# A router block that loads its operands in the order of use, picks the top four tile by tile, and issues the first token gather itself

## What was changed

**Loads.** SP's order becomes: `w_out[1]`, sample rows, `modS`, `ln1_g`, `ln1_b`, then `modP`, the prompt rows, and expert 0's gate and up weights. `bgu`, `br` and the eight DMAs of `wr` move to ScalarE's queue, ahead of its square roots. VectorE waits for the prompt rows and `modP` only before the second tile.

**TensorE's order.** Half of the first projection half of tile 1 moves behind the second sample half, and the transposes of `bgu` move behind `out_proj(2)`. The logits of the last tile go to PSUM bank 2.

**Norm.** The reciprocal of the root (`root`) comes after the pass that subtracts the mean.

**Top four.** Each tile is handled by itself, as soon as four of the five tiles have logits, by one maximum instruction, one index instruction, a cast, a comparison and a sum.

**Slots.** The number of chunks comes from an integer shift in place of a comparison with 17 thresholds, and loops over the four choices become single instructions over all of them (layout `[t, k]` in place of `[k, t]`).

**Gather.** The tile `xg` and its semaphore move to the outer scope; POOL issues the first gather in the router block, behind `row_done`.

```diff
@@ block_out_router, sync
-            sp.dma_start(xin[:, 0:NT, :], ...).then_inc(x_in7, 16)
-            sp.dma_start(xin[0:DEC, NT, :], ...).then_inc(x_in7, 16)
             md = G["mod_dram"]
-            sp.dma_start(modP, ...).then_inc(c_in7, 16)
+            sp.dma_start(xin[0:DEC, NT, :], ...).then_inc(c_in7, 16)
             sp.dma_start(modS, ...).then_inc(c_in7, 16)
             for i, n in enumerate(("ln1_g", "ln1_b")):
                 sp.dma_start(ln1[:, i], ...).then_inc(c_in7, 16)
-            for u in range(2):
-                for j in range(4):
-                    sp.dma_start(wr[32 * j:32 * j + 32, u::2], wr_rows[u, j])\
-                        .then_inc(w_in_, 16)
-            sp.dma_start(br[:], ...).then_inc(w_in_, 16)
-            sp.dma_start(bgu, io["moe_bgu"][0]).then_inc(w_in_, 16)
+            sp.dma_start(modP, ...).then_inc(x_in7, 16)
+            sp.dma_start(xin[:, 0:NT, :], ...).then_inc(x_in7, 16)
@@ tensor
             out_proj_sample(0)
-            out_proj_half(1, 0)
+            out_proj_half(1, 0, range(0, KD // 2))
             pe.wait_ge(w_o_in[1], 16)
             out_proj_sample(1).then_inc(o_mm, 1)
+            out_proj_half(1, 0, range(KD // 2, KD))
             out_proj_half(1, 1).then_inc(o_mm, 1)
+            out_proj(2)
             pe.wait_ge(w_in_, 16 * 10)
...
             m.then_inc(b_mm, 1)
-            out_proj(2)
@@ scalar
+            act.dma_start(bgu, io["moe_bgu"][0]).then_inc(w_in_, 16)
+            act.dma_start(br[:], ...).then_inc(w_in_, 16)
+            for u in range(2):
+                for j in range(4):
+                    act.dma_start(wr[32 * j:32 * j + 32, u::2], wr_rows[u, j]).then_inc(w_in_, 16)
@@ gpsimd
             pool.sem_inc(g_cst, 1)
+            pool.wait_ge(h2_st[0], 16 * ((NR + 1) // 2))
+            pool.wait_ge(h2_st[1], 16 * (NR // 2))
+            pool.wait_ge(row_done, 1)
+            g.indirect_dma_start(G["xg"][:], None, h_rows, bass.IndirectOffsetOnAxis(ap=rowtok[:, 0:1], axis=0))\
+                .then_inc(G["x_in"], 16)
@@ vector
                 L(v.scalar_tensor_tensor(x, x, DN_ALPHA, hh, ALU.mult, ALU.add))
-                norm(x, r, 2 * s)
+                norm(x, r)
                 L(v.scalar_tensor_tensor(x, x, mv[0:r, 0:1], ln1[0:r, 0], ALU.subtract, ALU.mult))
+                root(r, 2 * s)
...
-            v.wait_ge(l_mm, NR)
...
+            L(v.memset(ahead[:, 0], 0.0))
+            for s, t in enumerate(order):
+                r = rows_of(t)
+                v.wait_ge(l_mm, max(s + 1, NR - 1))
+                L(TT(logits[0:r, t], ps[0:r, lbank(s), t * E:(t + 1) * E], br[0:r], ALU.add))
+                L(v.max(out=top8[:, t], in_=logits[:, t]))
+                L(v.max_index(out=at8[:, t], in_max=top8[:, t], in_values=logits[:, t]))
+                L(v.tensor_copy(atf[:, t], at8[:, t, 0:TOPK]))
+                L(TT(oh[:, t], iot[:, 0:E].unsqueeze(1).broadcast_to((128, TOPK, E)), ke(atf[:, t]), ALU.is_equal))
+                L(v.tensor_reduce(T1[:, t], oh[:, t].rearrange("p k e -> p e k"), AX.X, ALU.add))
...
+                    L(TT(ahead[:, t + 1], ahead[:, t], T1[:, t], ALU.add))
...
-            L(TT(thr[:], thr[:], cnt.unsqueeze(2).broadcast_to((128, E, MAX_N)), ALU.is_lt))
-            L(v.tensor_reduce(nch[:], thr[:], AX.X, ALU.add))
-            L(v.tensor_scalar(nch[:], nch[:], 1.0, None, ALU.max))
+            L(v.tensor_scalar(whole[:], cnt, float(SLOTS - 1), None, ALU.add))
+            L(v.tensor_scalar(whole[:], whole[:], SHIFT, None, ALU.arith_shift_right))
+            L(v.tensor_scalar(nch[:], whole[:], 1.0, None, ALU.max))
...
-            for k in range(TOPK):
-                L(TT(tmp[:], oh[:, k], T1[:], ALU.mult))
-                L(v.tensor_reduce(slotf[:, k], tmp[:], AX.X, ALU.add))
+            L(TT(picked[:], oh[:], T1[:].unsqueeze(2).broadcast_to((128, NR, TOPK, E)), ALU.mult))
+            L(v.tensor_reduce(slotf[:].rearrange("p t k -> p (t k)"), tk(picked[:]), AX.X, ALU.add))
...
             L(v.tensor_scalar(rowtok[:, 0:MAX_CH], ps[:, 4, 0:MAX_CH], float(BLK), blkf[:, 0:1], ALU.mult, ALU.add))
+            v.sem_inc(row_done, 1)
@@ block_experts, gpsimd
             pool.sem_inc(o_free, 2)
-            gather(rowtok[:, 0:1])
             for g in range(1, 4):
                 ahead(g)
```

More of the change, by code:

```diff
@@ L173, in build @@
         G["late_in"] = sem("f_late_in")
+        G["xg"], G["x_in"] = sbt(top, "xg", [128, 256]), sem("m_x_in")
         G["h2_dram"] = nc.dram_tensor("h2_dram", (NTOK, D), F32, kind="Internal").ap()
@@ L2438, in block_out_router @@
     h2_st = [sem("r_h2_st0"), sem("r_h2_st1")]
-    x1_ok, g_cst, a_ok, rv, rp, ra, rg, rgt = (sem("r_" + n) for n in (
-        "x1_ok", "g_cst", "a_ok", "rv", "rp", "ra", "rg", "rgt"))
+    x1_ok, g_cst, a_ok, rv, rp, ra, rg, rgt, row_done = (sem("r_" + n) for n in (
+        "x1_ok", "g_cst", "a_ok", "rv", "rp", "ra", "rg", "rgt", "row_done"))
     strict = sbt(ctx, "strict", [128, 128])
@@ L2447, in block_out_router @@
     valid = sbt(ctx, "valid", [128, NR])
[L2448 to L2451, removed]
+    oh = cut(late, 2580, NR, TOPK, E)
+    T1 = cut(late, 3220, NR, E)
+    Gd = cut(late, 3380, NR, E)
+    ahead = cut(late, 3540, NR + 1, E)
+    picked = sbt(ctx, "picked7", [128, NR, TOPK, E])
+    top8 = sbt(ctx, "top8r", [128, NR, 8])
+    at8 = sbt(ctx, "at8r", [128, NR, 8], U32)
+    atf = sbt(ctx, "atfr", [128, NR, TOPK])
+    tops = sbt(ctx, "tops", [128, NR, TOPK])
     col = sbt(ctx, "col7", [128, NR])
[L2453 to L2456, removed]
+    whole = sbt(ctx, "whole7", [128, E], I32)
     nch = sbt(ctx, "nch", [128, E])
@@ L2459, in block_out_router @@
     firstc = sbt(ctx, "firstc", [128, E + 1])
[L2460 to L2464, removed]
+    slotf = sbt(ctx, "slotf", [128, NR, TOPK])
+    part = sbt(ctx, "part", [128, 2, NR, TOPK], I32)
+    partf = sbt(ctx, "partf", [128, 2, NR, TOPK])
+    LO = cut(late, 0, NR, TOPK, SLOTS)
+    HI = cut(late, 640, NR, TOPK, MAX_CH)
     blkf = sbt(ctx, "blkf", [128, 1])
@@ L2517, in out_proj_sample, with out_proj_half @@
                 return m
-            def out_proj_half(s, a):
+            def out_proj_half(s, a, ks=range(KD)):
                 t = order[s]
                 r = rows_of(t)
-                for k in range(KD):
+                for k in ks:
                     m = pe.matmul(ps[0:r, 2 * (s % 2) + a, :], mixT[:, k, t * 128:t * 128 + r], w_out[a][:, k, :],
@@ L2625, in norm, with root @@
                 v.sem_inc(var7, 1)
+            def root(r, n):
                 v.wait_ge(rs7, n + 1)
@@ L2656, in _ @@
                                              ALU.subtract, ALU.mult))
+                root(r, 2 * s + 1)
                 for g in range(4):
@@ L2683, in _ @@
-            for k in range(TOPK - 1, -1, -1):
-                L(TT(tops[:, k], tops[:, k], tops[:, 0], ALU.subtract))
-            v.sem_inc(a_ok, 1)
-            L(TT(T1[:], oh[:, 0], oh[:, 1], ALU.add))
-            for k in (2, 3):
-                L(TT(T1[:], T1[:], oh[:, k], ALU.add))
-            L(TT(T1[:], T1[:], e_(valid[:]), ALU.mult))
-            L(v.memset(ahead[:, 0], 0.0))
-            for t in range(NR):
-                L(TT(ahead[:, t + 1], ahead[:, t], T1[:, t], ALU.add))
-            v.sem_inc(rv, 1)
```

82 lines of the change are left out of this document (38 added, 44 removed).

## What the kernel has to compute

```python
    x = _layernorm(DN_ALPHA * x + g1 * (mix @ lp['w_out']), lp['ln1_g'], lp['ln1_b'])
    h = _layernorm(x) * (1.0 + sc2) + sh2
    x = _layernorm(DN_ALPHA * x + g2 * _moe(h, lp), lp['ln2_g'], lp['ln2_b'])
...
    logits = (x @ lp['moe_wr'] + lp['moe_br']).astype(jnp.float32)
    top_v, top_e = lax.top_k(logits, TOP_K)
    gate = jax.nn.softmax(top_v, axis=-1)
...
        gu = x[rows] @ wgu[e] + bgu[e]
        gt, up = jnp.split(gu, 2, axis=-1)
...
        return ((up + 1.0) * gt * jax.nn.sigmoid(SWIGLU_ALPHA * gt)) @ wd[e] + bd[e]
```

## Where the time went without the edit

| | us |
|---|---|
| median of 3 runs | 2034.58 (2033.42 to 2035.71) |
| the profiled execution, span from first to last instruction | 2032.1 |
| end of attention, first instruction of the router block | 741.3 |
| last h2 store issued | 842.85 |
| first gate and up matmul of the experts | 892.44 |

### One profiled run, no edit

How to read it: one execution, slowest core, us unless ns; L and a number is a source line. 1 busy time by engine, 2 the same in 40 slices (tenths; PEclk the granted TensorE clock), 3 DMA queues, 4 the chain that set the end, 5 groups by cost and what they waited for, 6 DMA issues and landing times. The chain is left out here.

```text
span 2032.1 us, 51829 instructions
## 1 busy us (share of the span) xinstructions
PE 1616.0 (80%) x20898; PEld 1107.1 (54%) x20899; DVE 918.4 (45%) x2313; ACT 241.3 (12%) x633; POOL 265.7 (13%) x515
## 2 busy tenths in 40 slices
PE   5999988787676658359988689689799889897665
PEld 4888787674453234336655356456466556564321
DVE  3253255557866737744433234234334334333218
ACT  1211211154450000100000000000000000000000
POOL 2000000132024000001111011111111111111030
PEclk8999999695788679569998799889899999998766
DMA  9652100416002435459999999999991989979983
GB/s 333 230 183 64 38 12 20 183 53 269 1 1 75 176 138 216 187 208 411 410 413 414 414 396 396 415 412 411 413 410 63 413 327 413 411 313 411 416 302 125
DMA packets 132048, 533.17 MB, mean 262 GB/s; under 512 B 19611, under 2 KB 36048, under 8 KB 97474
## 3 DMA queue, kind: packets, MB, share of 16 engines
q1 hardware_dynamic: 110426, 474.66, 59.2%
q0 software_dynamic: 19952, 56.76, 7.4%
q10 hardware_dynamic: 1600, 0.79, 0.2%
HBM read 509.20 MB, written 24.95 MB: 263 GB/s over the span
## 5 line engine op out<-in xcount | busy, mean ns | idle before, releaser
L2860 PE MATMUL ps<-wgu,xTm 128*32 128x256 f32 x10112 | 607.5, 398 | 96.2 <-DMA wgu<-in_moe_wgu 84.0
L2860 PEld LDWEIGHTS ps<-wgu,xTm 128*32 128x32 f32 x10112 | 401.2, 115 | 291.5 <-issue 157.1
L2928 DVE STREAM_TRANSPOSE gs<-ps 128x256 f32<-128x256 f32 x158 | 71.1, 450 | 446.6 <-PE ps L2860 446.6
L2873 PE MATMUL ps<-wd,aT 128*32 128x256 f32 x2528 | 163.3, 401 | 77.8 <-issue 44.3
L597 PE MATMUL ps<-hT,w_ring 128*128 128x260 f32 (+2 forms) x768 | 174.9, 389 | 2.0 <-DVE hT L640 2.0
L2873 PEld LDWEIGHTS ps<-wd,aT 128*32 128x32 f32 x2528 | 92.4, 114 | 145.9 <-issue 119.8
L597 PEld LDWEIGHTS ps<-hT,w_ring 128*128 128x128 f32 (+2 forms) x768 | 140.9, 185 | 31.8 <-issue 4.5
L2821 POOL COPY gidx<-rowtok 128x1 int32 (+1 forms) x79 | 14.3, 181 | 825.9 <-DVE xTm L2921 825.9
L2954 DVE COPY orow<-ps 128x256 f32 x79 | 33.6, 425 | 195.9 <-PE ps L2873 195.9
L2905 ACT ACTIVATE ones<-hx 128x128 f32<-128x128 f32 x79 | 24.5, 310 | 747.6 <-DVE hx L2932 747.6
L2817 POOL DMA_INDIRECT xg<-h_dram,gidx x79 | 79.6, 1007 | 64.6 <-POOL gidx L2821 64.6
(11 more groups left out here) (664 smaller groups left out, 1846.0 us busy)
## 6 DMA issues: line engine op xcount, KB each, us to landing
wgu<-in_moe_wgu SPq DMA_DIRECT2D x128, 2048.0 KB, 25.1
wd<-in_moe_wd SPq DMA_DIRECT2D x32, 2048.0 KB, 34.4
room<-in_moe_wd SPq DMA_DIRECT2D x16, 2048.0 KB, 31.9
mixT<-in_moe_wd SPq DMA_DIRECT2D x16, 2048.0 KB, 31.9
ada_ring<-in_w_ada SPq DMA_DIRECT2D x11, 2048.0 KB, 8.9
w_ring<-in_w_in SPq DMA_DIRECT2D x10, 1024.0 KB, 6.1
outbuf<-orow POOLq DMA_DIRECT2D x79, 128.0 KB, 8.1
outbuf<-zD SPq DMA_DIRECT2D x8, 512.0 KB
```

Source lines behind the costliest of these rows:

```text
L2860: m = pe.matmul(ps[32 * c:32 * c + 32, p, 0:256].rearrange("r (s j f) -> r s j f", s=2, j=4), xT[:, k, :], blocks[:, :, p, :, c, :], start ...
L2873: m = pe.matmul(ps[32 * c:32 * c + 32, 6, 0:256], aT[:, k, :], wd[b][k // 4][:, k % 4, 256 * c:256 * c + 256], start=(k == 0), stop=(k == ...
L2928: v.transpose(gs[:, p], ps[:, p, 0:256]).then_inc(gu_ev, 1)
```

## A guess before measuring

The first expert chunk's start was taken to bound the kernel, through a hole in the weight stream. Gains of 4.1 (front), 7.7 (top four), 2.75 (slots) and 3.2 (gather) sum to 17.75 us, giving 2016.8, range 2010.5 to 2022.0.

## On the chip

The kernel now needs 0.76% less time.

The changed kernel takes 2021.37 us (median of 4 runs, 2014.22 to 2023.48) against 2034.2 us (4 runs beside it, 2033.42 to 2035.71): a ratio of 0.9924 with a 95% interval of 0.9904 to 0.9943, that is 11.6 to 19.5 us. The forecast was 2016.8 with 2010.5 to 2022.0. The profiled execution, the fastest of the four, has a span of 2012.6 us against 2032.1, and a mean granted clock of 0.880 against 0.874.

The account below looks back on a forecast made before the run.

Parts of the forecast that it names:

- The frame: Expert stage: the first chunk's start sets the whole stage, so a microsecond saved ahead of it is saved at the end.
- The hole: Gap of about 21 us in the weight stream ahead of 910.99; claimed to shrink to about 12 without closing.
- rival 2: Weight stream bounds after all; with the gap closed only the front's 4.1 us counts, 2030.5 us; chance 0.06.
- rival 3: Slower: ScalarE, stuck issuing its ten loads, gives the first root late; 2042 us at T = 800; chance 0.04.
- Top four and slots: Router tail: the top-four choice gains 7.7 us (6.8 to 8.6), slot work 2.75 us (2.2 to 3.3).
- The front: Stretch from 741 to 843, up to the last h2 tile: 4.1 us gained, bounds 1.2 to 7.
- the delay of `w_out[1]`: Front: small loads moved ahead on ScalarE's queue delay this load by 0 to 3.9 us, taken as 2.0.
- Behind that root: Front after tile 3's square root: 1.3 us from the pass over x, 1.0 us from round trips.
- three round trips: Front: VectorE's waits on ScalarE, tile 3's second and both of tile 4, vanish under work; 1.0 us gained.
- The first gather: Tail, token numbers to first expert chunk: issuing it in the router gains 3.2 us, bounds 2.4 to 3.6.
- rival 4: Router's gather brings nothing because the block's end or the stream delays it; 3.2 us less, 2019.9, inside the forecast's range.
- rivals 1 and 4: Rival 1: small loads hold `w_out[1]` or the gap costs the clock, 2018.9 to 2022, chance 0.12; rival 4 as listed.

Follow-up runs that it names:

- all four edits: Changed kernel with undivided projection half, ScalarE's ten loads behind `w_out[1]`'s landing, gate copies on ScalarE, block end not waiting for POOL; 2015.11 us, ratio 0.9905 to kernel before.

## Looking back

### Why the prediction was right or wrong

**The frame was right.** The first chunk sets the stage: expert 2's issue to the end took 1119.5 to 1121.5 us in ten of the eleven profiles, however early it came (1124.39 with the gate copies moved). The hole stayed open, so rival 2 is out. ScalarE issued its ten loads in 5.2 us, from 736.80 to 742.01 (predicted about 5), and the first square root waited for VectorE's variance; rival 3 is out too. Its line in the timeline of the changed kernel:

```profile
758.73 0.20 ACT L2593 ACTIVATE rstd<-mv 8x1 f32<-8x1 f32 x1 [15.41 <-DVEq L2636]
```

**Top four and slots, right.** 7.80 for 7.7, 2.78 for 2.75. Two single prices missed in opposite directions: the index took 0.27 (0.09 to load, 0.18 to search) instead of 0.37, the sum over the masks 0.37 instead of 0.29. It reads with a stride, which is the likely cause: in the changed kernel a sum over 640 adjacent columns takes 0.82 us, as the prediction's slope has it, and one over 640 with a stride 1.31. No run changes the stride alone. Nor does a run take the slots or the norm back alone; their gains are read from their stretches.

**Slot matmuls, a term that was missing.** The 160 matmuls gave 1.29 us that the sum had at nothing. In the earlier trace rows they took 6.09, now 4.80. Windows of the kernel before, to be set beside those from 858 to 864 above:

```profile
876.00:879.00 3.00, 3.00 (x80) 3.00 (x76) 2.66 (x10) 0.00 (x0) 0.00 (x0) 0.50 1.02 408
879.00:882.00 3.00, 3.00 (x81) 2.55 (x73) 0.74 (x4) 0.00 (x0) 0.00 (x0) 0.73 0.78 307
```

Now the granted clock is 0.98 from 861 on, 2.6 us behind the first of these matmuls; before it was still 0.50 from 876 to 879, up to 3.7 us behind the first. The work is the same; what changed is how soon the clock rose after the idle time, and why it did stays open. In the other kernels the stretch to the token numbers took 5.3 to 6.0 us, so 0.6 to 1.3 were gained against the one profile of before.

**The front: the step that failed is the delay of `w_out[1]`, and a cost that the sum did not see.** I took 2.0 us between 0 and 3.9. Measured were 3.3 here (11.4 against 8.1), and 3.4 to 4.6 in the seven others that issue all ten loads at once (11.5 to 12.7). With `wr` beside it on the other queue it landed after 11.4 us and more, with all ten loads behind the landing after 9.3 and 8.6, with `bgu` alone behind it after 11.9: most of the delay is the small loads'. The Trainium skill's rule in "DMA: Bandwidth & Descriptors", section "Queues, rings and completion order", that an engine takes the queues in turn packet by packet, spoke for the upper end. The measured size sides with it; the traces show the delay and most of its cause, not the order of the packets.

Beside this the split itself was a cost. The prediction added "1.5 x 7.13" behind the sample half without asking what the undivided half would give. The earlier trace rows could have told: there the sample half starts at 752.01, so a landing at 751.4 would have cost nothing, and the work behind it would have ended at 752.01 + 3.63 + 7.13 = 762.8, where the prediction has 751.4 + 3.6 + 10.7 = 765.7. From the rows of the runs: with the split `out_proj(2)` starts 13.96 us behind the start of the sample half (765.55 - 751.59), with the whole half 10.53 (759.68 - 749.15), and there the sample half cannot start sooner than 10.67 behind the issue, when the whole half is through (all four edits). The split pays only if `w_out[1]` is in before 10.67 - 3.43 = 7.2 us; even the 8.1 of the earlier trace rows was later. And by leaving TensorE less work ahead of the landing it made the idle time longer, 4.13 us, and the sample half slow, 1.68 us. I had expected a gap of about 3 us there and charged half of 1.7; it was charged whole.

So the root of tile 3 came 77.34 us behind SP's first issue, before 77.48: 0.14 gained where the sum has 1.75. Over the six profiles with this front it came at 77.3 to 79.7, so in the mean nothing was gained up to there. **Behind that root** 1.50 were gained (22.54 us to the last h2 store, before 24.04) where the sum has 2.3. The pass over x moved under the root as predicted (VectorE waits 3.67 us for the root, with the pass done); with its 1.28 us gone, 0.2 is left for the three round trips that I had put at 1.0.

**The first gather: rival 4 happened, 0.35 for 3.2.** The failed sentence is that the end of the block "is hidden by the landing". It is not: the end waits for POOL, POOL's end waits for the landing, and the engines' first instructions of the next block come behind that. TensorE pays most, 2.29 us from transpose to matmul for 1.10 before. Without that wait the same gather gives 2.0 (10.54 - 8.53). The remaining 1.2 of the 3.2 are the issue, 0.87 behind the token numbers where I had put 0.1, and the gather itself, 6.57 us from issue to transpose in the kernel whose end doesn't wait (871.24 - 864.67), 0.84 more than before (891.34 - 885.61), where I had put 0.4. What POOL does in the 0.87 us stays open; VectorE's copies are ruled out.

**The first chunk**, left out of the sum with up to 2.5 us, gave 0.5: 9.16 us for 9.67. Over the kernels here it took 8.4 to 10.0.

So rivals 1 and 4, each priced on its own in the prediction, came together: 1.6 + 7.8 + 2.8 + 0.35 = 12.6, plus 1.3 from the clock, where the forecast had 17.75. By the prediction's own way of counting, 2034.58 - 13.94 = 2020.6; the measured median is 2021.37. What the prediction lacked is that corner as a case of its own, with both at once. That the median lies inside the range is in part luck: without the 1.3, which the prediction doesn't have, the same sum gives 2022.0, the range's edge. Luck, too, is that the first chunk starts at 873.96, beside the 874.5 of the forecast: 4.54 us of that lie ahead of the router block.

### What to carry to other kernels

A gather or load issued early from one block into the next helps only if the block's end doesn't wait for it: look which engine's outstanding work the end includes. Small loads on an idle engine's queue aren't free when a bulk load on another queue is being waited for, and holding them back can move the wait to their own user; ask for both landings. Before splitting a piece of work around an awaited load, work out from which landing time the split wins at all.

### What the runs showed of the hardware

- 144 KB of `wr` and `br` in runs of 128 bytes on ScalarE's queue delayed a 2 MB load on SP's queue by 2 to 4 us (8.6 and 9.3 us without them beside it, 11.4 to 12.7 with them), far more than their size at the 428 GB/s of the earlier trace rows (0.3 us).
- Idle times can cost TensorE more than themselves, as the granted clock falls around some of them (0.85 and 0.81 around 4.13 us, 0.73 behind 2.85). In the six kernels with the changed front the sample half came behind 4.13 to 5.46 us of waiting and took 5.31 to 6.52 us; behind 0.30 to 2.04 us, in four others, it took its 3.63. But a later projection half took 8.81 us in four kernels and 7.1 in seven, behind the same wait of 1.11 us.
- The end of a block that holds a gather of POOL came about 0.3 us behind the gather's landing; without that wait the next block began 1.60 us behind the token numbers.
- On 128 x 32 values VectorE's maximum of eight takes 0.20 us and its index 0.27, and summing 128 strided columns to 32 takes 0.37.
